# Window squares moved ahead of the gate, two ring loads held behind a raw chunk, the score mask added by a matmul, and the first feed-forward unit computed on tokens without the norm's root

**Trace summary.** One profiled execution on the slowest core, in us unless ns is written; L12 is line 12 of the kernel. 1 busy time (PEld: TensorE's weight loads), 2 busy tenths in 40 slices (PEclk: granted clock), 3 DMA queues, 4 the chain that ended last, 5 costly groups with the idle time before them and its releaser, 6 DMA issues.

```text
span 800.3 us, 13423 instructions; the slowest of 8 cores (794.3 to 800.3 us)
## 1 busy us (share of the span) xinstructions
PE 753.6 (94%) x5551; PEld 617.3 (77%) x5551; DVE 375.3 (47%) x704; ACT 276.7 (35%) x491; POOL 144.6 (18%) x78
## 2 busy tenths in 40 slices
PE   3799999999999999989999989999999999999985
PEld 3466677777788877868779778999999889776753
DVE  2366672668766656868346856000011325443311
ACT  4143444457677445564524542000100220111101
POOL 2122254225661354222400000000000000000000
PEclk9899999999999999999999999999999999999999
DMA  8977720343402158153107999999999899999994
GB/s 240 320 248 228 254 65 41 106 146 118 158 1 106 39 187 280 49 183 135 51 1 253 341 356 320 335 336 328 341 351 285 256 320 332 327 344 342 346 317 170
DMA packets 35432, 179.17 MB, mean 224 GB/s; under 512 B 4998, under 2 KB 6156, under 8 KB 18732
## 3 DMA queue, kind: packets, MB, share of 16 engines
q1 hardware_dynamic: 31692, 165.70, 62.1%
q10 hardware_dynamic: 3680, 12.62, 5.0%
HBM read 178.04 MB, written 0.26 MB: 223 GB/s over the span
## 4 chain that ended last, share of the span: by engine, by line
PE 72%; DMA 11%; DVE 6%; SPq 4%; ACT 3%; issue 2%; POOL 2%; ACTq 0%; DVEq 0%; POOLq 0%
PE ps L1694 16%; PE ps L2259 10%; PE ps L1784 5%; PE ps L1786 5%; PE ps L2204 5%; PE ps L1785 5%; DMA ring<-ffn_out_stream 4%; SPq L756 3%; DMA gate_w<-w_ada 3%; PE ps L1528 3%; PE ps L1529 2%; PE ps L1530 2%; DMA ada_w<-w_ada 2%; PE ps L2215 2%; DMA raw_both<-layer_stream 2%
## 5 line engine op out<-in xcount | busy, mean ns | idle before, releaser
L1694 PE MATMUL ps<-hq,ring 128*128 128x130 f32 (+1 forms) x1184 | 134.9, 275 | 0.2 <-DVE hq L2846 0.2
L1694 PEld LDWEIGHTS ps<-hq,ring 128*128 128x128 f32 x1184 | 133.6, 190 | 1.4 <-ACT rn L1386 0.8
L928 POOL TENSOR_TENSOR wl_both<-raw_both,wh_both 128x1024 fp32r<-128x1024 f32 x31 | 76.3, 2477 | 139.3 <-ACT wh_both L1170 76.6
L1784 PE MATMUL ps<-wh_both,xh 128*128 128x512 f32 x192 | 78.7, 410 | 0.6 <-POOL wl_both L928 0.6
L1786 PE MATMUL ps<-wl_both,xh 128*128 128x512 f32 x192 | 75.2, 392 | 0.0
L1785 PE MATMUL ps<-wh_both,xl 128*128 128x512 f32 x192 | 74.9, 390 | 0.0
L2259 PE MATMUL ps<-ring,h_own 128*64 128x256 f32 x608 | 72.2, 380 | 0.6 <-issue 0.6
L906 POOL TENSOR_TENSOR wl_both<-raw_both,wh_both 128x1024 fp32r<-128x1024 f32 x18 | 45.0, 2523 | 95.1 <-ACT wh_both L991 91.1
L2259 PEld LDWEIGHTS ps<-ring,h_own 128*64 128x64 f32 x608 | 42.8, 137 | 16.0 <-issue 1.0
L1528 PE MATMUL ps<-xh,wh_both 128*128 128x512 f32 x112 | 45.8, 409 | 1.6 <-ACT u_in L1148 1.0
L2638 DVE SCALAR_TENSOR_TENSOR conv<-u_in,conv_w,conv 128x512 f32<-128x512 f32 x42 | 45.8, 1091 | 1.5
(11 more groups left out here) (388 smaller groups left out, 1297.7 us busy)
## 6 DMA issues: line engine op xcount, KB each, us to landing
ring<-ffn_in_stream SPq DMA_DIRECT2D x44, 1024.0 KB, 24.7
ring<-own_stream SPq DMA_DIRECT2D x28, 1024.0 KB, 13.4
raw_both<-layer_stream SPq DMA_DIRECT2D x25, 1024.0 KB, 8.8
ring<-mixer_stream SPq DMA_DIRECT2D x12, 1024.0 KB, 7.0
ring<-layer_stream SPq DMA_DIRECT2D x11, 1024.0 KB, 10.8
ring<-ffn_out_stream SPq DMA_DIRECT2D x10, 1024.0 KB, 33.7
ada_w<-w_ada SPq DMA_DIRECT2D x16, 512.0 KB, 15.8
ada_late<-w_ada ACTq DMA_DIRECT2D x16, 512.0 KB, 8.1
```

Source lines behind the costliest of these rows:

```text
L928: last = nc.gpsimd.tensor_tensor(wl_both[:, :, cols], raw_both[:, :, cols], wh_both[:, :, cols].bitcast(F32), ALU.subtract)
L1694: last = nc.tensor.matmul(ps[:, bank + t, 0:width], wt[:, at_:at_ + P], src(k), start=(k == 0), stop=(k == KT - 1))
L1784: nc.tensor.matmul(dst, xh[:, k, cols], wh_both[:, :, w], start=(k == 0), stop=False)
```

**Old kernel.**

- time, median of 3 runs: 802.69 us (802.12 to 803.05)
- the profiled execution: 802.04 us; span of its slowest core (3) 800.3 us
- spans of the 8 cores: 794.3 to 800.3 us, granted clock 0.990 to 0.994
- busy on core 3: PE 753.6 us (94%), DVE 375.3, ACT 276.7, POOL 144.6
- DMA: 179.17 MB, mean 224 GB/s

**Task.**

```
# attention of the second layer, per query block
s = jnp.einsum('bqhmd,bkhmd->bhmqk', qi, k)
mask = key_chunk[None, :] <= qc[:, None]          # chunks of 64 tokens
p = softmax(where(mask, s, -inf))
attn = p[:, :, 0] - lam * p[:, :, 1]
# second block
x = x + 0.5 * swiglu(rmsnorm(x, ffn1_norm), w_in, w_out)   # (silu(h @ gate) * (h @ up)) @ w_out
```

**Modification.** It does four things. The squares of the window's 133 tokens become a stage of their own, `window_squares`, after part 5, ahead of `gate`. SP waits for raw chunk 23 to have landed before it issues ring loads 1 and 2. The mask is no longer added by DVE: a matmul of 8 rows (one for each chunk of 64 tokens) writes it into the bank ahead of each half's scores, from `unseen`, which holds for every query whether a chunk is unseen and for every key in which chunk it lies. The first part of `unseen_in` comes in two transfers that pick every 64th column of `masks`, turned to 8 rows; the second part is made by POOL, and DVE rounds it all once. The first feed-forward pair runs on `xg`, the tokens times the gain without the root; DVE multiplies both of its tiles by the root afterwards, and the constant products ahead of it are gone.

```
@@ second_order
-    after = {1: ["gate_rows"], 3: ["lr", "gate_turn"], 4: ["window_x"], 6: ["gate"], 7: ["gate_ln"],
+    after = {1: ["gate_rows"], 3: ["lr", "gate_turn"], 4: ["window_x"], 5: ["window_squares"], 6: ["gate"], 7: ["gate_ln"],
@@ SP
                             elif n == 1 and chunk + 2 * i == SKIPPED + 1:
+                                sp.wait_ge(raw_landed[1], 16 * ((chunk + 2 * i) // 2 + 1))
                                 ring_load(1)
                                 ring_load(2)
...
-            sp.dma_start(masks[:], ins["masks"]).then_inc(tables_in, 16)
+            for which in range(2):
+                sp.dma_start(unseen_in[:, which * P:which * P + P],
+                             ins["masks"][:, which, 0:S:CHUNK].rearrange("r c -> c r"),
+                             allow_slow_non_contiguous=True).then_inc(tables_in, 16)
@@ POOL, at its end
+            in_chunk = unseen_in[:, 2 * P:2 * P + S]
+            nc.gpsimd.memset(in_chunk, 1.0).then_inc(pool_step, 1)
...
+            nc.gpsimd.affine_select(out=in_chunk, in_=in_chunk, compare_op=ALU.is_ge, fill=0.0, base=0,
...
+            nc.gpsimd.affine_select(out=in_chunk, in_=in_chunk, compare_op=ALU.is_ge, fill=0.0, base=CHUNK - 1,
@@ ACT
             def window_norm():
 
-                act.wait_ge(w_x, 1)
-                nc.scalar.activation(sqq[:], xq[:], ACT.Square).then_inc(w_sq, 1)
                 act.wait_ge(w_ss, 1)
...
+                    elif stage == "window_squares":
+                        act.wait_ge(w_x, 1)
+                        nc.scalar.activation(sqq[:], xq[:], ACT.Square).then_inc(w_sq, 1)
...
-                nc.scalar.activation(act_out[:, f % 3, 0], ps[:, 2 * SLOT[pair], 0:W], ACT.Silu).then_inc(w_act, 1)
+                if f == 0:
+                    act.wait_ge(*rooted(1))
+                nc.scalar.activation(act_out[:, f % 3, 0], ps[:, 2 * SLOT[pair], 0:W] if f else by_root[:, 0], ACT.Silu
+                                     ).then_inc(w_act, 1)
@@ PE, window_score
+                of_rows = slice(s // HEADS * P, s // HEADS * P + P)
                 for m in range(2):
                     rows = slice(DK * m, DK * m + DK)
+                    nc.tensor.matmul(ps[:, bank + m], unseen[:, of_rows], unseen[:, 2 * P:2 * P + S], start=True, stop=False)
                     if s < HEADS:
-                        last = nc.tensor.matmul(ps[:, bank + m], qn[rows, s, 1:P + 1], keys[rows, s], start=True, stop=True)
+                        last = nc.tensor.matmul(ps[:, bank + m], qn[rows, s, 1:P + 1], keys[rows, s], start=False, stop=True)
@@ PE, second feed-forward input
-            constant_products(KEEP_CLOCK, 7)
-
-
-            for f in range(FT):
-                feature_pair((whole, whole), (lambda k: (w_h, KT + k + 1)) if f == 0 else None)
+
+
+            gained = (lambda k: xg[:, k]), W
+            feature_pair((gained, gained), lambda k: (w_h, KT + k + 1))
+            for f in range(1, FT):
+                feature_pair((whole, whole), (lambda k: (w_h, 2 * KT + k + 1)) if f == 1 else None)
@@ DVE
+            dve.wait_ge(tables_in, 32)
+            dve.wait_ge(pool_step, 19)
+            link(nc.vector.tensor_copy(unseen[:], unseen_in[:]))
             link(nc.vector.memset(q_beside[:], 0.0))
...
-                link(nc.vector.tensor_tensor(both, both, masks[:, s // HEADS].unsqueeze(1).to_broadcast([P, 2, S]), ALU.add))
...
+                nc.vector.tensor_scalar(xg[:, m], xw[:, m], gains[:, 0, m:m + 1], None, ALU.mult).then_inc(w_h, 1)
...
+                for t in range(2):
+                    dve.wait_ge(w_tile, tile_in + t + 1)
+                    link(nc.vector.tensor_tensor(by_root[:, t], ps[:, 2 * SLOT[pair_in] + t, 0:W], rw, ALU.mult))
+                    if t == 0:
+                        dve.sem_inc(rooted.sem, 1)
```

More of the change, by code:

```diff
@@ L524, in build @@
         v2_sq = at("v2_sq", [P, D], F32, at_sq + 4096)
-        masks = at("masks", [P, 2, S], F32, at_sq)
+        unseen_in = at("unseen_in", [NCH, 2 * P + S], F32, at_conv)
+        unseen = at("unseen", [NCH, 2 * P + S], F32R, at_sq)
         keys = at("keys", [P, HEADS, S], F32, at_kf)
@@ L554, in ffw @@
             return ffw_at[0][:, f] if f < FF_FIRST else ffw_at[1][:, f - FF_FIRST]
+        xg = ffw_at[0][:, FF_FIRST - KT:FF_FIRST]
+        by_root = at("by_root", [P, 2, W], F32, at_sq + 4 * 5 * W)
         def product_to(e):
@@ L709, in build @@
         act_done = Again(gk_turned, LAYERS)
+        rooted = Again(queries, 1)
         product_done = Again(decay_exp, 2 * LAYERS)
@@ L965, in _ @@
                     plain += c1 - c0
+            in_chunk = unseen_in[:, 2 * P:2 * P + S]
+            nc.gpsimd.memset(in_chunk, 1.0).then_inc(pool_step, 1)
+            pool.wait_ge(pool_step, 17)
+            nc.gpsimd.affine_select(out=in_chunk, in_=in_chunk, compare_op=ALU.is_ge, fill=0.0, base=0,
+                                    pattern=[[1, S]], channel_multiplier=-CHUNK).then_inc(pool_step, 1)
+            pool.wait_ge(pool_step, 18)
+            nc.gpsimd.affine_select(out=in_chunk, in_=in_chunk, compare_op=ALU.is_ge, fill=0.0, base=CHUNK - 1,
+                                    pattern=[[-1, S]], channel_multiplier=CHUNK).then_inc(pool_step, 1)
         N_CONST = 10
@@ L2096, in window_score @@
                             last = nc.tensor.matmul(ps[32 * h:32 * h + 32, bank + m], q_beside[rows, h], keys[rows, h],
-                                                    start=True, stop=True)
+                                                    start=False, stop=True)
                     last.then_inc(scores, 1)
@@ L2304, in _ @@
             for j in range(M_CX):
-                feature_pair((whole, whole), (lambda k: (w_h, 2 * KT + k + 1)) if j == 0 else None)
+                feature_pair((whole, whole), (lambda k: (w_h, 3 * KT + k + 1)) if j == 0 else None)
                 if j == 0:
@@ L2311, in _ @@
                     pe.wait_ge(v_normed, 1)
-                    pe.wait_ge(tables_in, 48)
+                    pe.wait_ge(tables_in, 64)
                 for i in range(2):
@@ L2817, in window_gated @@
                                         ).then_inc(o_normed, 1)
-            dve.wait_ge(tables_in, 16)
             window_biases(0)
@@ L2856, in ffn @@
                     dve.wait_ge(w_tile, tile_in + 2 * f + 2)
-                    nc.vector.tensor_tensor(ffw(f), ps[:, 2 * SLOT[pair] + 1, 0:W], act_out[:, f % 3, 0], ALU.mult
+                    nc.vector.tensor_tensor(ffw(f), ps[:, 2 * SLOT[pair] + 1, 0:W] if f else by_root[:, 1],
+                                            act_out[:, f % 3, 0], ALU.mult
                                             ).then_inc(ff_done, 1)
@@ L2877, in _ @@
             select(x_own[:], halves_of(xw), own_side)
-            dve.wait_ge(w_h, 3 * KT)
+            dve.wait_ge(w_h, 4 * KT)
             select(h_own[:], halves_of(hw), own_side)
@@ L2950, in _ @@
                 if j == SGU_FIRST:
-                    dve.wait_ge(tables_in, 48)
+                    dve.wait_ge(tables_in, 64)
                 for i in range(2 if SGU_FIRST <= j < SGU_FIRST + KT // 2 else 0):
```

**Outcome.** About level: a run takes 0.33% more time than it did.

The changed kernel is slower by a third of a percent: the ratio of its time to that of the kernel before is 1.0033 (95% interval 1.0022 to 1.0043), which on 803 us is 2.6 us (1.8 to 3.5). The forecast was +2.0 us, 804.7 in a range of 798.5 to 806.5; times 802.69 the ratio gives 805.3.

The account below looks back on a forecast made before the run. PE was taken to bound the kernel up to about 635 us, DMA behind it. Squares -2.2, first pair -2.1 and mask +6.4 sum to +2.1 on the profiled 802.04; with 0.65 for the median, 804.7 us, range 798.5 to 806.5.

Parts of the forecast that it names:

- Squares: Window's squares moved ahead of the gate: PE's sums start without the wait for them, -2.2 us.
- Ring loads: Ring loads 1 and 2 held behind raw chunk 23, where the DMA engines have slack: cost 0.
- Mask: Window attention: five scores with mask matmuls, less DVE's removed additions that PE waited for: net +6.4 us.
- d: Extra PE time per score from the mask products: 2.98 in place of 1.06 us, so 1.92 us more.
- The formula: Net PE cost of the mask over five scores, 5d - 3.2, held to be valid down to about d = 0.65.
- The price of 0.20 for a change: Each of four changes between 8 and 64 rows in a score costs PE 0.20 us.
- First pair: Second feed-forward input: first pair starts directly behind the sums, without root or constant products ahead, -2.1 us.
- The cap of 4 to 5 us from the loads: Dent in DMA share at 610 to 635 us: PE's gains stop counting once its idle DMA is filled.
- all is serial and changes are free or cost half: Second rival, scores: d = 1.12 to 1.5, whole kernel 800.8 to 802.7 us; chance 0.24.
- products of unlike rows overlap: Third rival, scores: mask and key products of the halves overlap, d = 0.46 to 0.9, 797.5 to 799.7 us; chance 0.20.
- the key products' rate for the mask: Fourth rival, scores: 8-row product takes 0.86 in place of 0.23, mask +12.7, kernel 811.1 us; chance 0.05.
- A loss of the squares' gain in the gate: Fifth rival: the gate's chain holds PE at its old time before 424, kernel 806.9 us; chance 0.05.

Follow-up runs that it names:

- the five kernels in the table's lower rows: Changed kernel with DVE's mask; masks first, 8 rows; masks first, 64 rows; each half, 64 rows; 64 rows, no constants: ratios 0.9930, 0.9921, 0.9909, 0.9925, 0.9863 to before.
- the masks-first kernel: Changed kernel with only the order altered, both 8-row mask products of a score ahead of both key products: ratio 0.9921 to the kernel before.
- The last kernel: Kernel with the 64-row mask table, with the constant products of steps 2 and 3 left out: ratio 0.9863 to the kernel before, median 792.19 us.
- the kernels between: Changed kernel with DVE's mask (0.9930), masks first in 8 rows (0.9921) or 64 rows (0.9909), or each half in turn, 64 rows (0.9925).

**Why the prediction was right, and where it missed.**

- **Squares: right in its wait, short by the clock.** The step fell by 2.23. What it left out is that the clock fell in or right behind that wait on 2 of 8 cores, the slowest two. On core 3 the sums took 3.45 in place of 1.84, 1.6 us more; on core 1 0.8 more in the sums and 0.8 in the products behind them. Alone the edit was worth 3.3. Counted by starts against a core of before without the fall, the five kernels in the table's lower rows gain 4.6, 4.4, 6.0, 4.6 and 8.2 us; their ratios give 1.0 to 2.8 us more. The 1.6 of the fall would cover most of that if the slowest core of before has it in most executions, which isn't shown.
- **Ring loads: 0, held.** SP waits 3.2 us for the raw chunk on core 3, and no wait for these loads appears on PE.
- **Mask: right.** d is 1.90 against 1.92. With the clock at 1.00 (core 7) the stretch is 5.93 longer up to `mixw` and 0.26 behind it, +6.2 against +6.4. The formula also gave the masks-first kernel (+0.1, measured +0.17). The price of 0.20 for a change, taken from 128 to 33 rows, holds for 8 to 64, but it was read with some luck: the 0.08 ahead of the 33-row products and the 0.12 behind the change back are parts of two different changes. The other two parts lie inside the row of eight, where the first start is followed by the second after 0.32 us in place of 0.216, and the last by the next product after 0.31; all four make about 0.4 for two changes, so 0.20 each. The 0.20 taken as the sum of both would have given 0.10 each, d = 1.5. By the Trainium skill ("TensorEngine Tiling (Array Packing)", Tiling Modes) a change of the tiling mode drains TensorE and one of the tile alone does not. The traces agree in where time goes: 0.20 us at every change of rows or of output width, none between rows 0 to 63 and 64 to 127.
- **The step that failed: the mask's sum took PE's clock as given.** The fall adds 117.38 - 115.73 = 1.65 us on most cores. A term for the clock was missing altogether, though the kernel carries constant products meant to keep it.
- **First pair: right.** 2.14 at its start and 0.30 in the pairs behind it, less 0.20 between `mixw` and the sums, where DVE now has eight multiplications more: -2.2 against -2.1.
- **Sum.** -2.2 - 0.1 (sums 1.84 to 1.74) - 2.2 + 6.2 + 1.65 = +3.3 on a core with the fall and +1.7 on one without; measured +2.6 (1.8 to 3.5), forecast +2.0. From the first layer product to the first `h_own` product the median core is 3.4 us later than before (594.8 against 591.4), so the end moved by about as much as PE, within the interval. The two omissions, +1.65 in the attention and up to -1.6 in the sums on the slowest core, have opposite signs. That the number came out near is in part luck.
- **The cap of 4 to 5 us from the loads is refuted.** The last kernel gains 11.0 us, with PE some 7.7 us earlier at its first `h_own` product (measured from the first layer product, median of cores: 583.7 against 591.4) and the rest from there to the end 165.4 against 167.0. These 9.3 us are of the median core; the slowest core of before has the 1.6 of the fall besides. In the kernels between, that rest lies from 166 to 169 without order, but these kernels ran on another chip. PE still waits for the last ring loads in the tail, on core 3 5.8 us before, 3.1 in the changed kernel and 3.5 in the last one; what sets the length of the tail stays open.
- **The rivals.** That all is serial and changes are free or cost half (a score of 2.2 to 2.6), that products of unlike rows overlap (1.5) and the key products' rate for the mask (4.2) are excluded by the 2.96. A loss of the squares' gain in the gate is excluded by the 3.3 us that the edit alone gave.

**What to carry to other kernels.**

Count the changes of shape between neighbouring matmuls, in contracted rows and in output width, and keep products that can share the array next to each other: four instructions in another order were worth 9.0 us, and padding 8 rows to 64 cost PE nothing. When work moves from one engine to another, ask again which constant products are still needed, as the engine that used to wait may now be the bound. In a sum made of PE's steps, write down a term for its clock behind each wait and for each stretch whose mix of products is new, even if its value is a guess.

**What the runs showed of the hardware.**

- A change of the array's shape costs 0.20 us each time: 128 to 8, 8 to 64, 64 to 8 rows, and 128 to 32 output columns at 64 rows. In the rows at 339.83 to 342.41 of before half of it stands ahead of the first product of the new shape and half ahead of the second. Products of 64 rows in different halves of the array run side by side, also when products of the two halves alternate: two mask products and two key products took 1.28 and 1.29 us in the two orders.
- The granted clock fell to the lower level for some 3.4 us in or behind scores of alternating 8-row and 64-row products though PE had no idle, on 11 of 14 cores in two profiles; and in or behind a wait of 2.1 us on 2 of 8 cores in each of two profiles. Each fall cost 1.6 to 1.7 us. It did not fall on 8 of 8 cores in a stretch with waits of 0.6 to 0.7 us and without constant products.
